# Attention values with queries on partitions, and a recurrence that opens with the context, in a hybrid layer kernel on eight cores

**Trace summary.** How to read it: one execution, slowest core, us unless ns; L and a number is a source line. 1 busy time by engine, 2 the same in 40 slices (tenths; PEclk the granted TensorE clock), 3 DMA queues, 4 the chain that set the end, 5 groups by cost and what they waited for, 6 DMA issues and landing times.

```text
span 741.8 us, 9312 instructions; the slowest of 8 cores (737.5 to 741.8 us)
## 1 busy us (share of the span) xinstructions
PE 589.4 (79%) x3578; PEld 498.2 (67%) x3578; DVE 454.9 (61%) x856; ACT 322.6 (43%) x515; POOL 221.8 (30%) x98
## 2 busy tenths in 40 slices
PE   3554899855667899968589996779499999999993
PEld 1223899754554356746477874457389999999993
DVE  2588265211646705867887777486846776677765
ACT  4413352433434317553444466512254455554532
POOL 0144331224000003414141221304055555555520
PEclk9855799897989899979799999589589999999997
DMA  8990428572300033514153533932045666666611
GB/s 260 327 317 2 142 73 268 171 175 76 147 1 0 1 113 126 185 58 163 51 178 140 178 114 91 310 110 83 31 143 170 186 188 194 175 195 180 191 32 57
DMA packets 23820, 103.90 MB, mean 140 GB/s; under 512 B 2400, under 2 KB 6496, under 8 KB 19936
## 3 DMA queue, kind: packets, MB, share of 16 engines
q1 hardware_dynamic: 21728, 94.91, 41.0%
q10 hardware_dynamic: 2048, 8.40, 3.6%
HBM read 99.09 MB, written 1.05 MB: 135 GB/s over the span
## 4 chain that ended last, share of the span: by engine, by line
PE 54%; DVE 17%; DMA 9%; ACT 7%; issue 6%; POOL 4%; SPq 2%; ACTq 0%; DVEq 0%; POOLq 0%
PE psum L1021 16%; PE psum L923 9%; PE psum L1034 8%; PE psum L850 6%; DMA wmod<-in_w_mod 6%; PE psum L903 3%; DMA win_raw<-in_w_in 3%; DVE gated_input L1300 2%; PE psum L991 2%; DVE x_own L1121 2%; PE psum L946 2%; PE psum L804 2%; POOL scan_input L529 2%; POOL gated_input L522 1%; DVE row_max L1238 1%
## 5 line engine op out<-in xcount | busy, mean ns | idle before, releaser
L548 POOL TENSOR_TENSOR stream_lo<-stream_raw,stream_hi 128x1024 fp32r<-128x1024 f32 x44 | 105.4, 2413 | 123.1 <-ACT stream_hi L736 93.9
L1021 PE MATMUL psum<-h_hi,stream_hi 128*128 128x258 f32 x352 | 101.5, 288 | 8.1 <-DVE h_lo L1445 8.0
L1021 PE MATMUL psum<-h_hi,stream_lo 128*128 128x258 f32 x352 | 100.5, 285 | 0.0
L1021 PE MATMUL psum<-h_lo,stream_hi 128*128 128x258 f32 x352 | 100.4, 285 | 0.0
L923 PE MATMUL psum<-x_unit,wxr 128*128 128x256 f32 x448 | 98.5, 381 | 0.5 <-issue 0.5
L923 PEld LDWEIGHTS psum<-x_unit,wxr 128*128 128x128 f32 x448 | 84.5, 190 | 16.9 <-issue 5.7
L850 PE MATMUL psum<-h_own_hi,win_hi 128*128 128x258 f32 (+4 forms) x176 | 59.3, 337 | 29.6 <-POOL win_lo L494 17.4
L522 POOL TENSOR_TENSOR gated_input<-gated_input,xc 128x1024 f32<-128x1024 f32 (+1 forms) x11 | 27.3, 2478 | 184.7 <-ACT gated_input L683 184.7
L1462 DVE TENSOR_TENSOR act<-silu_gate,conv_val 128x256 f32<-128x256 f32 x22 | 44.7, 2034 | 50.5 <-ACT silu_gate L779 50.4
L1021 PEld LDWEIGHTS psum<-h_hi,stream_hi 128*128 128x128 f32 x352 | 67.6, 192 | 9.7 <-issue 8.7
L946 PE MATMUL psum<-xc,gate_w 128*128 128x256 f32 (+1 forms) x176 | 49.5, 435 | 30.3 <-issue 14.2
(11 more groups left out here) (249 smaller groups left out, 1237.5 us busy)
## 6 DMA issues: line engine op xcount, KB each, us to landing
stream_raw<-in_stream SPq DMA_DIRECT2D x66, 512.0 KB, 4.0
wmod_rest<-in_w_mod SPq DMA_DIRECT2D x8, 2048.0 KB, 9.7
wmod<-in_w_mod SPq DMA_DIRECT2D x4, 2048.0 KB, 25.7
win_raw<-in_w_in SPq DMA_DIRECT2D x14, 512.0 KB, 5.2
x_tokens<-in_x_tokens ACTq DMA_DIRECT2D x7, 1024.0 KB, 7.0
x_unit<-in_x_units SPq DMA_DIRECT2D x7, 1024.0 KB, 5.7
gate_w<-in_gates SPq DMA_DIRECT2D x11, 512.0 KB, 4.2
x_own<-in_x_own SPq DMA_DIRECT2D x4, 1046.0 KB, 12.7
```

Of the source, the lines that this page charges most:

```text
L548: nc.gpsimd.tensor_tensor(s_lo[c][:], s_raw[raw_at(n)][:], s_hi[c][:].bitcast(F32), ALU.subtract).then_inc(s_slo["pool"], 1)
L1021: mm = pe.matmul(psum[:, bank, 0:EXT], w_part[c][:, kt, :], x_part[:, kt, :], start=(kt == 0 and w_part is s_hi and x_part is h2_hi), stop ...
```

**Old kernel.**

| | us |
|---|---|
| median of 3 runs | 746.89 (744.5 to 747.52) |
| profiled execution, its own time | 743.61 |
| its span on core 2, the slowest | 741.8 |
| spans of the eight cores | 737.5 to 741.8 |
| mean granted TensorE clock, by core | 0.886 to 0.900 |

**Computes.**

```python
# attention: 8 query heads of 64, 2 key/value heads; each block of 128 queries sees
# 3 blocks of 128 keys, masked to a reach of 128, and 256 context keys, and a sink logit
p = softmax(concat([s_loc, s_ctx, s_sink]))          # 384 + 256 + 1
o = p_loc @ v_band + p_ctx @ v_ctx
a_l = rms_norm(o, gn_attn)

# recurrence, in both directions; the context (256 tokens) is scanned first
r = sigmoid(x @ w_a + b_a);  i = sigmoid(x @ w_i + b_i)
log_a = -8 * r * softplus(-lam);  a = exp(log_a)
u = sqrt(1 - exp(2 * log_a)) * (i * x)
h[t] = a[t] * h[t-1] + u[t]                          # 512 channels
rnn_l = rms_norm(gelu(xg) * (h_forward + h_backward), gn_rnn)
out = concat([rnn_l, a_l]) @ w_out
```

**Patch.** It has three parts. The attention's own heads are summed with the transposed probabilities stationary and 64 value columns moving, one head in every step, so that queries are on partitions; the sums are divided out of these products, by group, into `o_tok`, and the probabilities themselves are no longer normalised. The result is transposed to `oT` after unit 0 is projected. The halo heads keep the old form, but are copied once for all four. The transposed probabilities lie in a ring of four heads. The recurrence does the two context passes ahead of unit 0, and the passes are distributed anew over the steps. A dummy sigmoid of one column (`sigmoid_table`) stands behind each step's roots. In the diff `sp_q` is SyncE, `nc.gpsimd` GpSimd, `act` ScalarE, `pe` TensorE and `dve` VectorE.

```diff
-PV_AT, OUT_AT = {}, {}
-for _g, _u in LAST_OF.items():
-    _parts = [(0, 2), (2, 4), (4, 5)] if HALO_GROUPS <= _g < N_GROUPS - 1 else [(0, KEY_BLOCKS)]
...
-SUMS_AT = N_ATT - 8
+PT_RING = 4
+N_HALO = HALO_GROUPS
+SUMMED_AT = {LAST_OF[g] + 1: g for g in range(N_HALO, N_GROUPS)}
+SCALED_AT = {LAST_OF[g] + 5: g for g in range(N_HALO, N_GROUPS)}
+ATT_STEPS = max(SCALED_AT) + 1
+TAPS_AT = {5 + 2 * i: i for i in range(TAPS)}
...
-STEP_PASSES = [[0, 1], [2, 3], [4, 5], [6], [7], [8], [9]]
+FIRST_PASSES = [0, 1]
+STEP_PASSES = [[2, 3], [4], [5], [6], [7], [8], [9]]
...
-                sp_q.wait_ge(s_pv, N_GROUPS)
+                sp_q.wait_ge(s_pv, N_ATT)
                 load_mod2(0)
+                for p in FIRST_PASSES:
+                    load_gates(p + GATE_RING)
...
+                for p in FIRST_PASSES:
+                    gate_input(p)
+                pool.wait_ge(s_gsig, 1)
+                nc.gpsimd.tensor_tensor(gel[:], gel[:], xg[:], ALU.mult).then_inc(s_gel, 1)
+                for p in FIRST_PASSES:
+                    scan_input(p)
...
+                    if u == N_HALO + 4:
+                        act.wait_ge(s_pv, N_HALO)
+                        src, dst = halo_heads_out(psum, oT, 0)
+                        act.activation(dst, src, ACT.Copy).then_inc(s_oa, 1)
...
+                        if u < N_HALO:
+                            act.activation(sink_exp[:, u:u + 1], ..., ACT.Exp, ...).then_inc(s_sx, 1)
...
+                    if u in SUMMED_AT:
+                        G = SUMMED_AT[u]
+                        act.wait_ge(s_snk, G - N_HALO + 1)
+                        act.activation(sink_exp[:, c0:c0 + PER_KV], sink_exp[:, c0:c0 + PER_KV], ACT.Exp).then_inc(s_sxg, 1)
...
+                gates(0)
+                act.wait_ge(s_gpre, 1)
+                act.activation(gel[:], gel[:], ACT.Sigmoid, scale=GELU_C).then_inc(s_gsig, 1)
+                rate_tanh(0)
+                gates(1)
+                rate_tanh(1)
+                decays(FIRST_PASSES)
+                sigmoid_table()        
+                for blk in range(OWN // P):
+                    act.wait_ge(s_ot, blk + 1)
+                    act.activation(oT[:, :, 1 + blk * P:1 + (blk + 1) * P], psum[:, 2 + blk, :]..., ACT.Copy).then_inc(s_oc, 1)
                 for j in range(UNITS):
...
                     decays(STEP_PASSES[j])
...
+                    sigmoid_table()
                     take_row(j)
...
-                        pe.wait_ge(s_pn, c + 1)
+                        if c < N_HALO:
+                            pe.wait_ge(s_pn, c + 1)
+                        else:
+                            pe.wait_ge(s_ex, c + 1)
...
-                        if c == SUMS_AT:
+                        if c == 0:
                             unit_row(pe, psum[:, 6, 256:512], tok_rstd, ident, 0, s_trs, s_row)
...
+                    if 4 <= u < N_ATT + 4:
+                        c = u - 4
+                        pe.wait_ge(s_pca, c + 1)
+                        pe.wait_ge(s_pcv, c + 1)
+                        if c == N_HALO:
+                            pe.wait_ge(s_oa, 1)
+                            pe.wait_ge(s_ov, 1)
+                        if G > N_HALO and w["hh"] == 0:
+                            pe.wait_ge(s_on, G - N_HALO)
+                        for b in range(KEY_BLOCKS):
+                            if c < N_HALO:
+                                mm = pe.matmul(psum[0:HEAD, 7, c * P:(c + 1) * P], v_b, pT[c % PT_RING][:, b, :], ...)
+                            else:
+                                mm = pe.matmul(psum[:, 7, at:at + HEAD], pT[c % PT_RING][:, b, :], v_b, ...)
+                        mm.then_inc(s_pv, 1)
...
+                for p in FIRST_PASSES:
+                    gate_products(p)
                 for j in range(UNITS):
...
+                        pe.wait_ge(s_on, SUM_PARTS)
+                        for blk in range(OWN // P):
+                            for t in range(RT):
+                                tp = pe.transpose(psum[:, 2 + blk, t * P:(t + 1) * P], o_tok[:, blk, t * P:(t + 1) * P], ident[:])
+                            tp.then_inc(s_ot, 1)
...
+                    if u in SCALED_AT:
+                        dve.wait_ge(s_pv, LAST_OF[G] + 1)
+                        dve.tensor_tensor(o_tok[:, blk, at:at + PER_KV * HEAD]..., psum[:, 7, at:at + PER_KV * HEAD]...,
+                                          inv_sum[:, c0:c0 + PER_KV]...broadcast..., ALU.mult).then_inc(s_on, 1)
...
-                    if 1 <= u <= N_ATT:
+                    if 1 <= u <= N_HALO:
...
+                    if u in TAPS_AT:
+                        convolve_tap(0, TAPS_AT[u])
...
+                for p in FIRST_PASSES:
+                    decay_rate(p)
+                convolve(1)
+                for p in FIRST_PASSES:
+                    input_scale(p)
+                for p in FIRST_PASSES:
+                    scan(p)
                 for j in range(UNITS):
...
-                        if p == 4:
-                            convolve(3)
...
-                    convolve({0: 1, 1: 2}.get(j, 2 + j))
+                    convolve(2 + j)
```

More of the change, by code:

```diff
@@ L199, in build @@
         mod_row = sb("mod_row", [P, CHUNK])
+        idle = sb("table_load_only", [P, 1])
         rbc = [sb(f"unit_rstd_rows{i}", [P, UNIT]) for i in range(2)]
@@ L241, in build @@
                 prob = [sb(f"prob{i}", [P, BAND], F32, zz) for i in range(2)]
-                pT = [sb(f"probT{i}", [P, 5, PER_KV, P], F32, zz) for i in range(2)]
+                pT = [sb(f"probT{i}", [P, KEY_BLOCKS, P], F32, zz) for i in range(PT_RING)]
+                o_tok = sb("attention_tokens", [P, OWN // P, N_HEADS * HEAD], F32, zz)
             sb("place_of_stream_lo", [P, KD, UNIT], F32, z)
@@ L708, in take_row, with sigmoid_table @@
                     act.activation(mod_row[:], psum[:, 7, :], ACT.Copy).then_inc(s_row2, 1)
+                def sigmoid_table():
+                    act.activation(idle[:], par[:, 0:1], ACT.Sigmoid)
+                gates(0)
[8 more added lines that the diff above has]
+                    act.wait_ge(s_ot, blk + 1)
+                    act.activation(oT[:, :, 1 + blk * P:1 + (blk + 1) * P], psum[:, 2 + blk, :].rearrange("p (t q) -> p t q", t=RT), ACT.Copy).then_inc(s_oc, 1)
                 for j in range(UNITS):
                     if j == 1:
-                        act.wait_ge(s_ov, N_GROUPS)
-                        act.wait_ge(s_oa, N_GROUPS)
+                        act.wait_ge(s_ov, 1)
+                        act.wait_ge(s_oa, 1)
+                        act.wait_ge(s_oc, 2)
                         act.wait_ge(s_wxr, RT)
@@ L917, in project_unit @@
                         pe.wait_ge(s_rs, j + 1)
+                    if j == 1:
+                        pe.wait_ge(s_oc, 2)
                     if j >= 2:
@@ L1228, in _ @@
                         dve.wait_ge(s_pt, c + 1)
[L1229 removed]
+                        if c == 0:
                             dve.wait_ge(s_row, 1)
                             dve.tensor_copy(rbc[0][:], psum[:, 6, 256:512]).then_inc(s_rs, 1)
[L1232 to L1234 removed]
+                        if c >= PT_RING:
+                            dve.wait_ge(s_pv, c - PT_RING + 1)
+                        dve.tensor_copy(pT[c % PT_RING][:, 4, :], psum[:, 6, (c % 2) * P:(c % 2 + 1) * P]).then_inc(s_pcv, 1)
                     if u < N_ATT:
@@ L1249, in _ @@
                         dve.tensor_scalar(prob[c % 2][:], prob[c % 2][:], inv_sum[:, c:c + 1], None, ALU.mult).then_inc(s_pn, 1)
-                    if u in OUT_AT:
-                        G = OUT_AT[u]
-                        dve.wait_ge(s_oa, G + 1)
-                        src, dst = heads_out(psum, oT, G, 1)
-                        dve.tensor_copy(dst, src).then_inc(s_ov, 1)
-                    if SUMS_AT + 1 < u <= SUMS_AT + 1 + TAPS:
-                        convolve_tap(0, u - SUMS_AT - 2)
+                    if u - 1 in SUMMED_AT or u in SUMMED_AT:
+                        G = SUMMED_AT[u - 1] if u - 1 in SUMMED_AT else SUMMED_AT[u]
+                        c0 = LAST_OF[G] - PER_KV + 1
+                        heads = slice(c0, c0 + PER_KV)
+                        if u in SUMMED_AT:
+                            dve.wait_ge(s_nm, c0 + PER_KV)
+                            dve.tensor_tensor(sink_exp[:, heads], col("sink", ATT[c0]["sink"], PER_KV), neg_max[:, heads], ALU.add).then_inc(s_snk, 1)
+                        else:
+                            dve.wait_ge(s_sxg, G - N_HALO + 1)
+                            v.did(dve.tensor_tensor(inv_sum[:, heads], sink_exp[:, heads], row_sum[:, heads], ALU.add))
+                            v.settle()
+                            v.did(dve.reciprocal(inv_sum[:, heads], inv_sum[:, heads]))
+                            v.settle()
+                    if u in TAPS_AT:
+                        convolve_tap(0, TAPS_AT[u])
                 def take_unit(j):
```

85 lines of the change are left out of this document (31 added, 54 removed).

**Outcome.** New time over old: 0.9377, so faster.

The changed kernel took 699.4 us (median of 4 runs, 697.9 to 700.8) against 745.7 us of the kernel before in the same series (744.3 to 747.5): ratio 0.9377, 95% interval 0.9346 to 0.9409. It is 46 us faster; 706.6 was forecast, and the range 698 to 720 holds it. Its profiled execution took 700.8 us. In some executions the cores of one half of the chip, or of both, are granted 0.81 of TensorE's clock over long stretches and take longer; times, ratios and stage lengths here come from executions and cores without that, unless it is said.

The account below looks back on a forecast made before the run. TensorE idles in the attention and the recurrence's opening, and bounds the later steps. Attention 23.3 plus recurrence 17.0 make 40.3 us off the profiled 743.6, giving 703.3; with the median 3.3 above, 706.6, range 698 to 720.

Parts of the forecast that it names:

- The ring that closes over two steps: Attention: scores through exponential and copy to the waiting transpose, 3.64 us, then transposes and values; 2.73 us a step.
- P: Attention: TensorE's narrow value products of one head, taken at 1.15 us, between 1.0 and 1.3.
- T: Attention: TensorE's transposes of one head's probabilities, taken at 0.67 us a step.
- The taps and the halo copy: Attention: four convolution taps on VectorE add 1.7 us, the single copy of the halo heads 0.5.
- T0: The end of the attention's last values, forecast at 245.4 us; the recurrence's times are counted from it.
- the moved sum and the reduction: Recurrence: sum of the attention's squares moved a step later, 1.0 us; reduction showing before pass 4's rates, 0.5.
- the 1.3 us for the load before pass 9: Behind unit 6: the sigmoid table load before pass 9's gates goes, a gain of 1.3 us.
- Value products paced by their weight loads: Rival, attention: narrow value products take 0.19 us each, 12 us of the gain go, 718.6 us; chance 0.16.
- Steps held at 22 us by VectorE's chain: Rival, recurrence: VectorE's 20.1 us chain replaces the table load, 7.7 us of gain go, 714.3 us; chance 0.15.
- Slower by a half clock in the attention: Rival: granted clock falls in the attention, 6.4 us a step, 770 us in all; chance 0.03.
- The attention held by ScalarE and VectorE at 3.6 us: Rival: attention steps stay at 3.6 us, pass 2 gives back 14 us, no gain, 746.9 us; chance 0.03.
- More, below 698: Rival: taps hidden, values at 1.0 us a head, convolution free of GpSimd, below 698 us; chance 0.05.

Follow-up runs that it names:

- the doubled products: Changed kernel with every own head's narrow value products made twice: 714.0 and 713.6 us, ratio 0.9563.
- the experiment: Changed kernel without the dummy sigmoids that load the table ahead: 708.8, 709.0, 707.3 us, ratio 0.9503.
- the filling: Changed kernel plus products nobody reads in two idle TensorE stretches of its last part: 719 to 734 us, 687.3 to 696.4 on cores 0 to 5.
- two kernels: Changed kernel plus one-per-step convolution and unread products in three idle TensorE stretches, third into bank 2 or 3; five gate products wrongly narrowed: 716.6 to 718.2, 716.2 to 719.1 us.

**Why the prediction was right, and where it was off.**

**The attention: mechanism right, gain 1.2 us too small.** The ring that closes over two steps was forecast at 2.73 us a step and is 2.62. The terms that were mis-sized are P, 1.15 us taken and 1.04 measured, and T, 0.67 taken and 0.57 measured (207.57 to 208.14). With them the prediction's own ring, 3.64 + 0.57 + 1.04, is 5.25 us over two steps, and the trace has 5.24. The rule of the Trainium skill ("TensorE: Matmul & The Clock Gate", section LDWEIGHTS), a load's columns over 1.2 in ns, gave 1.07 us a head; the trace, at 1.04 with 128 stationary columns, agrees. The far bound, wide loads at 0.19 us each, fell twice: by the row, and by the doubled products (0.92 us a head). The taps and the halo copy were put at 1.7 + 0.5 us; the stands that show are 0.60, 1.09 and 0.94, 2.6 us. One of the prediction's own signs of being wrong so appeared, by little: a tap that holds up a step by more than 1 us.

How the gain divides was not in the prediction. Two experiments, each taking one piece out of the changed kernel, give the single halo copy 15.0 us and the normalising 5.5; if they add, which no run shows, some 4 are left for the rest. The prediction read the halo groups' stands as 2.5 us each and had no term for the clock that falls behind them.

**The recurrence: each place as forecast, one term too large.** First records at T0, unit 0 covered, unit 1 at T0 + 44.9 (44.8 forecast), steps of 20.7 (20.7 forecast). The loads: 7.4 us for six by the experiment against 7.7. Unit 6 ends 162.7 us behind T0 (its last record starts at 162.3) where 163.3, with the 0.5 for the reduction 163.8, were forecast: the moved sum and the reduction cost less than the 1.5 set for them (unit 6 starts 104.0 us behind unit 1, 395.08 - 291.08, where five steps alone are 103.5).

**The tail: the 1.3 us for the load before pass 9 were given back.** This step failed in its place though its load is gone. On core 5 the sum of the mix squares, 456.54 below, waits 5.04 us for VectorE, and it and the out tiles behind it then run at the half clock. The kernel before, core 2, second fence, waited 4.42 us and ran both faster.

```profile
456.54 1.20 PE L987 MATMUL psum<-mix_square_sum,ones 128*128 128x258 f32 x2 [5.04 <-DVE mod_rest L1374]
458.26 6.00 PE L1032 MATMUL psum<-attention_out,w_out 128*128 128x258 f32 x16 [0.52 <-DVE token_mean_square L1384]
```

```profile
497.07 0.68 PE L950 MATMUL psum<-mix_square_sum,ones 128*128 128x258 f32 x2 [4.42 <-DVE mod_rest L1314]
498.27 5.19 PE L991 MATMUL psum<-attention_out,w_out 128*128 128x258 f32 x16 [0.52 <-DVE token_mean_square L1324]
```

That is 0.52 and 0.81 us, the 1.3 that were gained. With the filling put there in the changed kernel the same two took 0.68 and 3.75 us (core 0) and the tail lost 1.9 us, which bears the clock out as the cause.

**The feed-forward part: 3.5 us that the prediction did not have.** It left this stage out as not touched. Its length depends on when the clock comes back in its opening (1.5 us) and on whether it falls at the first down product (2.0 us). That a shift of what comes earlier changes both is the likely reason, but no run shows what decides it; as far as the runs tell, it was luck that this part came out at its shorter length here.

**The sum.** 1.2 us more in the attention, 1.2 in the recurrence and 3.5 in the feed-forward part, less 1.1 in the tail, are 4.8 us more than forecast. From this 2.3 go, as the slowest core after, core 5, reached its first scores at 183.1 us and the slowest before, core 2, at 180.8, in a part that is the same in both. So the profiled execution took 700.8 us, 2.5 below the 703.3 forecast for it. The other 4.7 of the 7.2 us by which the median missed lie in the distance of a profiled execution to the median: 3.3 us below it before, which the forecast kept, and 1.4 above it after.

**The rivals.** Value products paced by their weight loads: fell. Steps held at 22 us by VectorE's chain: fell, 20.7. Slower by a half clock in the attention: the clock was 1.00 from 200 us on, but the mechanism is real, as the halo copy by group shows, where two waits of 2.35 us came before the fall and all four with it cost 15 us. The attention held by ScalarE and VectorE at 3.6 us: fell. More, below 698: fell, though its values at 1.0 us came true; the taps were not hidden.

**What to carry to other kernels.**

Work with no dependence on the critical input (here the projection of unit 0) should stand under the chain of the other engines, not ahead of it. A table load goes behind the last use of the old table, where ScalarE is free, and not in front of the data that need the new one. And keep a term of a few us for stages that the change doesn't touch when TensorE idles at their start: by where the clock comes back and falls in them, their length differed here by 3.5 us.

**What the runs showed of the hardware.**

- A stage with the same instructions took 216.2 to 216.4 us on seven cores of one execution and 219.3 on the eighth. Half of the difference lies in how late the clock came back in its opening, half in a stretch of 4 us at granted clock 0.57 behind a stand of 1.8 us, which the others did not have.
- Behind the second of two waits of 2.35 us in the attention the clock fell to the half, and 17 of the next 28 us were spent there, 10 of them with TensorE busy without a gap.
- f32 products with 128 stationary columns and 64 moving ones follow each other at 0.104 us a record, hardly more than those with 2 (0.10), and about as fast as transposes of 128 (0.11 to 0.13).
- A recurrence in which TensorE never idled was granted a steady 0.81 for some 145 us on all eight cores in two kernels and on two cores of a third, and 1.00 on the six others of that execution. Its cause is not known.
- A table load took 1.28 us, and the activation behind it started 1.29 us after the load did, also where the load followed other work of ScalarE at once (378.71 to 380.00).
